# Reciprocal row sums: split, turned by one transposition and spread by one product

### What does this kernel compute?

```python
def block(i):
    ...
    logits = (jnp.einsum('bqhd,bkhd->bhqk', qb, k).astype(jnp.float32) * scale
              + (fq[..., None] - f_cum[:, :, None, :]))
    logits = jnp.where(qpos[:, None] >= key_pos[None, :], logits, -jnp.inf)
    probs = jax.nn.softmax(logits, axis=-1).astype(v.dtype)
    return jnp.einsum('bhqk,bkhd->bqhd', probs, v)
```

### Which lines change?

The probabilities' row sums are stored in another order of columns, so that one head's reciprocals for the upper and the lower 64 partitions lie side by side. `inverse` moves from the fourth to the third group. ScalarE rounds the eight reciprocals of each row to float32r, GpSimd subtracts to get the rest, and the 16 columns are turned by one transposition (`turn_inverses`) between `outputs(g - 1, 2)` and `outputs(g - 1, 3)`. VectorE multiplies the 16 rows with a mask of four blocks (`own_blocks`), ahead of the group's second maximum, and `spread` is one product of 16 x 128 by 16 x 512. GpSimd builds the masks when the value projection has ended, and computes the low halves of head g - 2 ahead of its splits of head g; those of head 0 stand behind its other preparations.

```diff
@@ -283,6 +283,11 @@
     nmx = sb("nmx", [P, 8], F32, A_XL + 34432)
     prob = [sb(f"prob{i}", [P, (1536, 1024)[i]], F32, A_XL + 18432 + 6144 * i) for i in range(2)]
     v_keys = sb("v_keys", [P, 8, D], F32, A_Y)
+    rsplit = sb("rsplit", [P, 2, NB, 2], F32R, A_XL + 29184)
+    spread_to = sb("spread_to", [H, 2, DH], F32, A_XL + 28672)
+    spread_to_r = sb("spread_to_r", [H, 2, DH], F32R, A_XL + 29696)
+    own_block = sb("own_block", [H, 4, 1], F32, A_XL + 29312)
+    rinvT = sb("rinvT", [H, 4, P], F32R, A_H + 32768)
     rinv_row = sb("rinv_row", [P, 512], F32, A_Y + 32768)
 
     NK = NPG * PAGE
@@ -443,7 +448,14 @@
 
         def turned(slot):
 
-            return slot + 1 - (slot >= SPREAD_SLOT)
+            g, r = slot // HEAD_SLOTS, slot % HEAD_SLOTS
+            heads_turned = g if g == H else max(g - (r < SPREAD_SLOT), 0)
+            return slot + 1 - (slot >= SPREAD_SLOT) + heads_turned
+
+        def sum_col(i):
+
+            qb = QBS[i % NI]
+            return NI * (i // NI % 2) + 4 * (1 - qb % 2) + qb // 2
 
         def taken(slot):
 
@@ -1025,6 +1037,13 @@
                     .then_inc(low_split, 1)
                 pool.wait_ge(low_split, 2 * g + 2)
 
+            def low_inverses(g):
+
+                c = NI * (g % 2)
+                pool.wait_ge(rinv_s, 4 * g + 2)
+                nc.gpsimd.tensor_tensor(rsplit[:, g % 2, :, 1], rinv[:, c:c + NI, 0], rsplit[:, g % 2, :, 0].bitcast(F32),
+                                        ALU.subtract).then_inc(rinv_s, 1)
+
             def store_v(tb):
 
                 t0, n = TOKB[tb]
@@ -1067,6 +1086,19 @@
                 pool.dma_start(v_page[b % 2][:, pg, :], v_pages[ds(page, 1)].rearrange("o t d -> (o t) d"))\
                     .then_inc(page_landed[pg], 16)
 
+            pool.wait_ge(acc_ready, V_END)
+            pool.memset(spread_to[:, :, :], 1.0).then_inc(consts, 1)
+            pool.memset(own_block[:, :, :], 0.0).then_inc(consts, 1)
+            pool.wait_ge(consts, 8)
+            mask(spread_to[:, :, :], [[-8, 2], [0, DH]], 0, 1, fill=0.0)
+            mask(own_block[:, :, 0], [[-2, 4]], 0, 1, ALU.not_equal, 1.0)
+            pool.wait_ge(consts, 10)
+            mask(spread_to[:, :, :], [[8, 2], [0, DH]], 7, -1, fill=0.0)
+            mask(own_block[:, :, 0], [[-2, 4]], -1, 1, ALU.not_equal, 1.0)
+            pool.wait_ge(consts, 12)
+            mask(own_block[:, :, 0], [[-2, 4]], -8, 1, ALU.not_equal, 1.0)
+            pool.wait_ge(consts, 13)
+            mask(own_block[:, :, 0], [[-2, 4]], -9, 1, ALU.not_equal, 1.0)
             keys_in(2)
             queries_in(2)
             load_rows(2)
@@ -1076,11 +1108,11 @@
             pool.memset(nexpand[:, :], 0.0).then_inc(consts, 1)
             pool.memset(qsel[:, :], 0.0).then_inc(consts, 1)
             pool.memset(wmask[:, :], 0.0).then_inc(consts, 1)
-            pool.wait_ge(consts, 9)
+            pool.wait_ge(consts, 17)
             mask(nexpand[:, :], [[1, H], [0, NQ]], 0, -1, ALU.not_equal, -1.0)
             mask(qsel[:, :], [[0, H], [1, NQ]], 0, -1, ALU.not_equal, 1.0)
             mask(wmask[:, :], [[1, 120]], -56, 0)
-            pool.wait_ge(consts, 12)
+            pool.wait_ge(consts, 20)
             mask(wmask[:, :], [[-1, 120]], 56, 1)
             for r in range(2):
                 pool.wait_ge(rows_stored[r], 16 * 5)
@@ -1090,6 +1122,7 @@
                 .then_inc(new_landed, 16)
             pool.wait_ge(table_landed, 16)
             pool.wait_ge(qbd_zero, 2)
+            low_inverses(0)
             for g in range(3, H):
                 keys_in(g)
                 queries_in(g)
@@ -1097,8 +1130,11 @@
                 if g < 3 + 8:
                     store_v(g - 3)
                     load_v(0, g - 3)
+                low_inverses(g - 2)
                 low_keys(g)
                 low_queries(g)
+            for g in range(H - 2, H):
+                low_inverses(g)
 
 
             pool.wait_ge(pv_done, NPAIRS)
@@ -1726,7 +1762,7 @@
                     act_e.wait_ge(pt_ready, turned(slot_of(i // 2 - 2, -1)))
                 c0, c1 = prob_cols(i)
                 A(prob[i // 2 % 2][:, c0:c1], s_view(i), ACT.Exp, bias=nmx[:, i % 4:i % 4 + 1],
-                  accum_out=rsum[:, i % 16:i % 16 + 1]).then_inc(exp_done, 1)
+                  accum_out=rsum[:, sum_col(i):sum_col(i) + 1]).then_inc(exp_done, 1)
 
             def take_probT(G):
 
@@ -1751,8 +1787,18 @@
             act_e.wait_ge(acc_ready, V_END)
             for i in range(4):
                 exps(i)
+            act_e.wait_ge(consts, 14)
+            A(spread_to_r[:, :, :], spread_to[:, :, :], ACT.Copy).then_inc(mask_ready, 1)
+            def high_inverses(g):
+
+                c = NI * (g % 2)
+                act_e.wait_ge(rinv_s, 4 * g + 1)
+                A(rsplit[:, g % 2, :, 0], rinv[:, c:c + NI, 0], ACT.Copy).then_inc(rinv_s, 1)
+
             for G in range(NGROUPS):
                 take_probT(G)
+                if G % 4 == 3:
+                    high_inverses(G // 4)
                 if G + 2 < NGROUPS:
                     exps(2 * G + 4)
                     exps(2 * G + 5)
@@ -1815,7 +1861,7 @@
                 if not last:
                     next_in(b + 1, st_mid(b, first)[0])
 
-            act_e.wait_ge(consts, 13)
+            act_e.wait_ge(consts, 21)
             A(nexpand_r[:, :], nexpand[:, :], ACT.Copy).then_inc(mask_ready, 1)
             next_in(0, 3)
             sequence(0, 0, True, False)
@@ -2666,6 +2712,14 @@
                 c = NI * (g % 2)
                 V.reciprocal(rinv[:, c:c + NI, 0], rsum[:, c:c + NI]).then_inc(rinv_s, 1)
 
+            def own_blocks(g):
+
+                dve.wait_ge(pt_ready, turned(spread_slot(g)) - 1)
+                if g == 0:
+                    dve.wait_ge(consts, 14)
+                V.tensor_tensor(rinvT[:, :, :], psum[0:H, 5:6, 0:P].broadcast_to([H, 4, P]),
+                                own_block[:, :, :].broadcast_to([H, 4, P]), ALU.mult).then_inc(rinv_s, 1)
+
             def normed(g):
 
                 dve.wait_ge(pv_done, NI // 2 * (g + 1))
@@ -2684,14 +2738,17 @@
                     maxes(2 * G + 4)
                 take_probT(G, 0)
                 take_probT(G, 1)
+                if G % 4 == 0 and G:
+                    own_blocks(G // 4 - 1)
                 if G + 2 < NGROUPS:
                     maxes(2 * G + 5)
                 if G % 4 == 0:
                     take_probT(G, 2)
                     if G:
                         normed(G // 4 - 1)
-                elif G % 4 == 3:
+                elif G % 4 == 2:
                     inverse(G // 4)
+            own_blocks(H - 1)
             normed(H - 1)
 
 
@@ -3445,16 +3502,20 @@
                                     start=c == 0, stop=c == qb[u])
                 ins.then_inc(pv_done, 1)
 
+            def turn_inverses(g):
+
+                pe.wait_ge(rinv_s, 4 * g + 3)
+                pe.wait_ge(pt_act, taken(spread_slot(g) - 2))
+                nc.tensor.transpose(psum[0:H, 5, 0:P], rsplit[:, g % 2, :, :].rearrange("p k s -> p (k s)").bitcast(F32),
+                                    ident[:, :]).then_inc(pt_ready, 1)
+
             def spread(g):
 
-                pe.wait_ge(rinv_s, g + 1)
-                pe.wait_ge(pt_act, taken(spread_slot(g) - 2))
-                for pair in PAIRS:
-                    for u in range(2):
-                        k = QBS.index(pair[u])
-                        ins = M(psum[DH * u:DH * u + DH, 5, P * (pair[u] // 2):P * (pair[u] // 2) + P],
-                                rinv[:, NI * (g % 2) + k, :].broadcast_to([P, DH]), ident[:, :], start=True, stop=True)
-                ins.then_inc(pt_ready, 1)
+                if g == 0:
+                    pe.wait_ge(mask_ready, 3)
+                pe.wait_ge(rinv_s, 4 * g + 4)
+                M(psum[:, 5, :], spread_to_r[:, :, :].rearrange("k u d -> k (u d)"),
+                  rinvT[:, :, :].rearrange("k p q -> k (p q)"), start=True, stop=True).then_inc(pt_ready, 1)
 
             pe.wait_ge(tr_act, TR_V + NTB - 2)
             pe.wait_ge(tr_dve, TR_V + NTB - 2)
@@ -3473,6 +3534,7 @@
                 if G % 4 == 0:
                     if g:
                         outputs(g - 1, 2, slot_of(G - 1, 1))
+                        turn_inverses(g - 1)
                         outputs(g - 1, 3, slot_of(G - 1, 1))
                         spread(g - 1)
                     transpose_probs(G, 2)
@@ -3481,6 +3543,7 @@
                 elif G % 4 == 3:
                     outputs(g, 1, slot_of(G - 1, 1))
             outputs(H - 1, 2, slot_of(NGROUPS - 1, 1))
+            turn_inverses(H - 1)
             outputs(H - 1, 3, slot_of(NGROUPS - 1, 1))
             spread(H - 1)
 
@@ -3490,8 +3553,8 @@
             pe.wait_ge(pt_act, taken(spread_slot(H - 1)))
             pe.wait_ge(pt_dve, taken(HEAD_SLOTS * H - 1))
             pe.wait_ge(o_taken, H)
-            pe.wait_ge(consts, 13)
-            pe.wait_ge(mask_ready, 3)
+            pe.wait_ge(consts, 21)
```

(1 more changed line is left out.)

### What did one profiled run look like?

How to read it: one execution, slowest core, us unless ns; L and a number is a source line. 1 busy time by engine, 2 the same in 40 slices (tenths; PEclk the granted TensorE clock), 3 DMA queues, 4 the chain that set the end, 5 groups by cost and what they waited for, 6 DMA issues and landing times.

```text
span 3034.7 us, 52698 instructions
## 1 busy us (share of the span) xinstructions
PE 2978.2 (98%) x21120; PEld 2853.3 (94%) x21120; DVE 1895.5 (62%) x2703; ACT 1011.8 (33%) x1711; POOL 783.5 (26%) x662
## 2 busy tenths in 40 slices
PE   8999999999999999999999999999999999999999
PEld 8999999999999999999978887669999999999998
DVE  5444266777787777453336666652867877767762
ACT  4111353222221116332235554443532222211262
POOL 1000004666650001000015651210056666300111
PEclk9999999999999999999999999999999999999999
DMA  3111112222232221123267865962212222322212
GB/s 110 42 43 47 43 49 65 71 73 86 72 122 87 86 93 42 42 102 113 96 168 174 193 130 207 398 243 101 71 50 72 86 69 75 110 107 93 72 49 73
DMA packets 248165, 305.55 MB, mean 101 GB/s; under 512 B 20853, under 2 KB 185717, under 8 KB 247682
## 3 DMA queue, kind: packets, MB, share of 16 engines
q1 hardware_dynamic: 223922, 222.59, 23.0%
q0 software_dynamic: 24016, 79.77, 8.6%
HBM read 238.47 MB, written 47.07 MB: 94 GB/s over the span
## 4 chain that ended last, share of the span: by engine, by line
PE 81%; DVE 4%; ACT 2%; issue 2%; DMA 1%; POOL 0%; DVEq 0%; ACTq 0%
PE psum L2820 20%; PE psum L2822 20%; PE psum L2821 20%; PE psum L3444 2%; PE psum L2846 2%; PE psum L3430 2%; PE psum L2840 2%; PE psum L2841 2%; PE psum L3415 1%; PE psum L3510 1%; PE psum L3416 1%; PE psum L3569 1%; PE psum L3383 1%; PE psum L3385 1%; PE psum L3384 1%
## 5 line engine op out<-in xcount | busy, mean ns | idle before, releaser
L2820 PE MATMUL psum<-xs_hi,form_high 128*128 128x272 f32 x1152 | 333.8, 290 | 10.8 <-DVE xs_lo L2232 10.8
L2822 PE MATMUL psum<-xs_hi,form_low 128*128 128x272 f32 x1152 | 334.3, 290 | 0.0
L2821 PE MATMUL psum<-xs_lo,form_high 128*128 128x272 f32 x1152 | 333.9, 290 | 0.0
L1148 ACT ACTIVATE w_hi<-raw 128x1024 fp32r<-128x1024 f32 x118 | 125.0, 1059 | 619.9 <-DVEq L1876 299.5
L2822 PE MATMUL psum<-hid_hi,w_lo 128*128 128x384 f32 (+1 forms) x1008 | 330.5, 328 | 0.0
L2820 PE MATMUL psum<-hid_hi,w_hi 128*128 128x384 f32 (+1 forms) x1008 | 330.1, 327 | 0.0
L2821 PE MATMUL psum<-hid_lo,w_hi 128*128 128x384 f32 (+1 forms) x1008 | 329.6, 327 | 0.0
L2363 DVE TENSOR_TENSOR y<-y,psum 128x384 f32<-128x384 f32 (+1 forms) x480 | 247.1, 530 | 116.6 <-PE psum L2822 115.6
L2840 PE MATMUL psum<-xs_hi,w_hi 128*128 128x384 f32 (+1 forms) x912 | 294.2, 327 | 0.0
L2841 PE MATMUL psum<-xs_hi,w_lo 128*128 128x384 f32 (+1 forms) x912 | 293.1, 326 | 0.0
L2820 PE MATMUL psum<-xs_hi,w_hi 128*128 128x384 f32 (+1 forms) x864 | 285.7, 331 | 0.2
(11 more groups left out here) (386 smaller groups left out, 7157.1 us busy)
## 6 DMA issues: line engine op xcount, KB each, us to landing
kpage<-in_cache_k SPq DMA_DIRECT2D x64, 512.0 KB, 8.3
v_page<-in_cache_v POOLq DMA_DIRECT2D x64, 512.0 KB, 6.6
hid_scratch<-gbuf SPq DMA_DIRECT2D x88, 272.0 KB, 2.2
hid_raw<-hid_scratch SPq DMA_DIRECT2D x22, 1088.0 KB, 5.2
raw<-in_w_down SPq DMA_DIRECT2D x42, 512.0 KB, 6.2
pair<-in_w_gate SPq DMA_DIRECT2D x36, 512.0 KB, 4.3
pair<-in_w_up SPq DMA_DIRECT2D x36, 512.0 KB, 4.9
raw<-in_w_in SPq DMA_DIRECT2D x24, 512.0 KB, 3.8
```

The source lines that it names most:

```text
L1148: A(out[:, :], src[:, :], ACT.Copy).then_inc(hi_ready, 1)
L2820: M(out, wh, xh, start=first, stop=False)
L2821: M(out, wh, xl, start=False, stop=False)
L2822: return M(out, wl, xh, start=False, stop=last)
```

### What were the times without the change?

| what | value |
|---|---|
| median of 3 runs | 3038.16 us (3036.18 to 3038.82) |
| the profiled execution | 3036.4 us, span 3034.7 us |
| granted TensorE clock, mean of the execution | 0.996 |
| TensorE busy, whole span | 2978.2 us (98%) |
| VectorE / ScalarE / GpSimd busy, whole span | 1895.5 / 1011.8 / 783.5 us |
| prompt attention, first scores to last `spread` | 1609.4 to 1859.7 us |
| TensorE busy from 1700 to 1740 us | 40.00 of 40.00 us |
| VectorE / ScalarE / GpSimd busy there | 25.51 / 22.72 / 24.89 us |

### Faster or slower?

Change in run time: +0.26%.

The changed kernel takes 3045.39 us (median of 16 runs, 3042.33 to 3051.06), the kernel before beside it 3037.53 us (16 runs, 3035.03 to 3040.10). The ratio is 1.0026, with a 95% interval of 1.0019 to 1.0032: slower by 7.9 us (5.8 to 9.7 us, the interval times 3037.5).

A forecast was written before the change was run, and what follows sets the result against it. TensorE was taken to bound the stage, so removed TensorE time shortens the kernel. 8 us gained in fifteen heads less 5.3 us of waiting in head 0 gave about 2.7 us gained: 3035.5 us, between 3029 and 3042.

The forecast's parts named there:

- Head 0 waits about 5.3 us for GpSimd: Head 0: TensorE wants the low halves at about 1630.7, GpSimd computes them only after 1635.65; about 5.3 us lost.
- It stands for about 5.3 us, once: Head 0: TensorE's new wait comes a single time; ScalarE and VectorE only catch up meanwhile.
- Each head gains 0.54 us: Spread, per head: 1.25 us removed, less 0.31 us of new work and 0.4 us of waiting; 8 us for fifteen heads.
- VectorE's round trip holds TensorE for 0.35 us: Between transposition and spread, per head: 1.15 us through VectorE, covered by 0.8 us of outputs; TensorE waits some 0.35 us.
- the way there and back: Transposition through VectorE to spread: 0.27 us transposition, 0.69 us VectorE, two hand-overs; 1.15 us in all.
- its cover: The 14 of 36 outputs that TensorE runs during VectorE's round trip, put at 0.8 us.
- The hand-overs: Two passings between engines, TensorE to VectorE and back, estimated at 0.1 us each.
- The transposition costs 0.07 us: TensorE, per head: the transposition's share of the new pair's 0.07 + 0.24 us; output products start every 0.06 us.
- The product was undercharged: Spread, per head: one single-pass product of 512 columns was charged 0.24 us on TensorE.
- GpSimd's split of keys and queries might hold TensorE in 13 heads: Splits queue behind low halves; 0.9 us wait per head cancels the 8 us, ending near 3047 us; slower given 0.11.
- The sum: Whole kernel: 8 us gained in fifteen heads less 5.3 us in head 0, about 2.7 us gained, near 3035.5 us.

### Why was the prediction wrong?

The main cause of the measured 7.9 us is one wait in head 0 with the half clock that it brings. TensorE turns head 0's reciprocals only when GpSimd has made their low halves, and GpSimd's list has them behind the split of head 2's queries, the memsets and selects for the sample stage (the part of the kernel behind the prompt attention) and a transfer. With the low halves alone moved to an earlier place the kernel took 3039.59 us beside 3038.22 us, a ratio of 1.0003 (0.9994 to 1.0012) where the change has 1.0026; with the wait alone put into the kernel before it took 3045.28 us, a ratio of 1.0024 (1.0014 to 1.0033).

The forecast was 2.7 us gained, and 7.9 us were lost. Of these 10.6 us some 6.7 are the heads' gain, which was put too high, and some 3.4, by a second profile of the changed kernel, the half clock, which was put at nothing.

- **Head 0 waits about 5.3 us for GpSimd.** Right in place, cause and size: a second profile of the changed kernel shows 5.2 us, and the kernel before with such a wait 4.9 us. (GpSimd's list has five memsets there, not three; the time was read from a row behind all of them.) In the first profile only 3.0 us were left, because a stretch at half clock had made TensorE late already.
- **"It stands for about 5.3 us, once", and nothing more.** This step missed. TensorE's granted clock fell during the wait, from 1.00 to 0.50, that is from 2.4 to 1.2 GHz, after no TensorE instruction had run since about 1629 us, and it stayed low until 1642 us. That added some 3.5 us in the changed kernel and 2.5 us in the kernel before with a wait. In the first profile, with a wait of 3.0 us, it stayed at 1.00. The Trainium skill, page TensorE: Matmul & The Clock Gate, section What's actually happening, says that the array drops to 1.2 GHz when it idles and is released by activity; the trace agrees (0.56 in the window of the idle time, 0.50 behind it). The price of this wait was therefore 8.7 us in the changed kernel and 7.4 us in the kernel before, and not 5.3.
- **Each head gains 0.54 us.** This step failed most: a head gained 0.08 us (15.37 to 15.28 us), 1.3 us in all where 8 us were forecast. The prediction took 1.25 us of removed busy time, charged 0.31 us for two new instructions and 0.4 us for a wait for VectorE. Measured by what runs without one step or the other took, one product in place of the sixteen gains 0.46 us a head, the transposition costs 0.37 us, and VectorE's step nothing.
- **VectorE's round trip holds TensorE for 0.35 us.** Wrong. Without VectorE's product with the block mask the heads came at the same 15.28 us, and the spread started 1.22 us behind the transposition in place of 1.23 us. The product's 0.68 us were forecast well, but the way there and back was shorter than the forecast 1.15 us and its cover longer than the forecast 0.8 us: from the start of the transposition's load at 1714.52 us VectorE was done at 1715.52 us, and the loads of the outputs that cover it ended at 1715.58 us. The hand-overs, put at 0.1 us each without a row, were 0.03 us to VectorE (1629.03 to 1629.06 us, in the run with the low halves moved ahead) and at most 0.23 us back to TensorE (1715.52 to 1715.75 us), of which 0.17 us stand there without VectorE's step as well.
- **The transposition costs 0.07 us.** Wrong by a factor of five: with it left out as well a head took 14.91 us, so that it costs 0.37 us. The product was undercharged too: from the start of its load to the next one it is 0.43 us, and I had charged 0.24 us from a row between two products of another kind; 0.17 us of idle time ahead of it come on top.
- **What the new instructions pay with.** They are idle gaps at changes from one kind of stationary tile to another. Before, outputs and spreads both load 64 columns on 128 rows, and no gap lies between them; one of 0.17 us follows. After, the list goes from 64 columns to the transposition's 16 (0.17 us), back to 64 (0.12 us, from 1714.61 to 1714.73), to a tile of 16 rows by 128 (0.17 us) and to 128 by 128 (0.25 us): 0.71 us against 0.17 us. That it is the tile and not the semaphore fits two things: the gap ahead of the spread stayed when VectorE's step was gone, and the old spread, which stood behind two semaphore waits as well, had none. Not every change of shape has a gap: from 128 rows by 128 columns to 68 by 128, in the scores, there is none. So the tile as the cause is argued from the rows; no run changed the shape alone. The Trainium skill, page TensorEngine Tiling (Array Packing), section Key Properties, says that changing the tiling mode drains TensorE; these gaps agree with it.
- **GpSimd's split of keys and queries might hold TensorE in 13 heads.** This was the prediction's way to a slower kernel. It did not happen: apart from head 0 TensorE waits for GpSimd nowhere in the stage, and the heads came evenly. That the kernel is slower has another cause than the one that was named for it.
- **The sum.** Forecast were 8 us gained and 5.3 us lost. In the undisturbed second profile it is 1.3 us gained and 8.7 us lost: from ScalarE's evacuation of values to its copy of head 15's spread row it took 260.84 us (1604.51 to 1865.35) and in the kernel before 253.37 us (1606.41 to 1859.78), 7.5 us more, near the measured 7.9 us (5.8 to 9.7). In the first profile wait and half clock made 5.7 us, and a further 3.7 us (its lag behind the kernel before is 5.8 us at head 15's copy and 9.6 us at ScalarE's copy that the kernel before has at 2040.37 us) came in the sample stage, with 2.1 us of waits for pages of keys and a granted clock of 0.57 from 1893 to 1897 us. The second profile has no such page waits, and its lag there goes from 5.6 to 5.8 us. The run with the low halves moved ahead, level with the kernel before in total, was 3.5 us ahead of it at the end of the attention (1856.25 against 1859.78 us), of which 2.1 us were there before the stage began, and 0.8 us ahead at 2267 us. Of its lead 1.7 us went up to 1904 us, where it waited 2.6 us for pages of keys, and 1.3 us in half clock behind a wait near 2260 us, where the two profiles of the kernel before with a wait lose the same 1.3 us. Such waits stand in three of the five profiles with the change or a variant of it, and in none of the three of the kernel before with or without a wait. Whether the change brings them is left open, and so is whether the gain in the heads reaches the end of the kernel: the total of the run with the low halves moved ahead can't be told from that of the kernel before.

### What carries over to other kernels?

When a step that TensorE needs is handed to another engine, look up where it falls in that engine's list for the first round of the loop as well as in the steady state: preparations that cost nothing before can stand in front of it, and one wait of 5 us cost 7.4 to 8.7 us. Price a TensorE instruction by the distance between loads in rows where the same change of tile shape occurs, and not by its own duration: one small transposition between products of another shape cost 0.37 us a head. A fall in TensorE's busy time (7.6 us here) is a gain only if the distance between the instructions around it shrinks by as much.

### What did the runs show of the hardware?

- The granted clock of TensorE fell to half during a wait of 5 us and stayed there for 5 to 8 us of full work behind it. Each of the two profiles with a wait above 4.5 us in head 0 shows it; those of the kernel before, of the run with the low halves moved ahead and of the run without the transposition have 1.00 there, and so has the first profile of the changed kernel, with its wait of 3.0 us.
- Near 2260 us TensorE waits 5.4 us for VectorE in every profile, the kernel before included (up to 2262.54 us there), and in all eight the granted clock was 0.50 behind it. How long it stayed there differs: the kernel before has 0.50 and 0.66 in the windows from 2262 and 2264 us, and the run with the low halves moved ahead, which is 2.1 us earlier there, 0.50 in three windows from 2260 to 2266 us and then lost 1.3 us of its lead.
- The clock also fell in some executions at the start of the attention, where TensorE pauses for about 1 us twice in the kernel before too: in 3 of 8 profiles (the changed kernel's first, the short wait in the kernel before, and the run without VectorE's step, which has no wait in head 0). So it came with the change and without it. It cost from 2.7 to 4.2 us in the three.
- Idle gaps on TensorE between a stationary tile of 64 columns and one of 128 or 16 columns, and between one of 16 rows and one of 128, took 0.12 to 0.25 us at full clock and 0.22 to 0.44 us at half clock; between the outputs and the old spreads, where the shape stayed, there was none, though a semaphore stood between, and none from 128 by 128 to 68 by 128.
- GpSimd cleared 16 columns on 128 partitions in 0.05 us a piece (32 in 1.54 us), where one memset of 256 columns took about 0.28 us.
